# Pooling projection and w_pool folded into one matrix on chip

## The chip, the cores and the metric

One Trainium2 chip, eight cores, all running the same program on different tokens. Each core has 2,048 of the 16,384 tokens and works alone. The metric is the device time of the slowest core in microseconds. Each core has TensorE (PE in the profile, PEld for its weight loads), VectorE (DVE), ScalarE (ACT), GpSimd (POOL), SyncE (SP) and 16 DMA engines.

## The reference

The layer is a hybrid block: two gated token mixers side by side, then a gated feed-forward part with a short convolution. Only the first mixer matters here. With x of shape (2, 8192, 1024):

```python
h = rmsnorm(x, g_pre_mix[l]) * (1.0 + sc1) + sh1          # sc1, sh1 come from c @ w_ada
proj = h @ w_in[l]                                        # 1024 -> 6144
u_pool, u_x, u_b, u_c, z_a, z_b = split(proj)             # six times 1024 columns
pg = causal_multiscale_pool(u_pool)                       # windows 2, 4, 8, 16: mean(window) - u
y_a = einsum('bsgc,gcd->bsgd', pg, w_pool[l]) * pool_scale[l]   # 4 groups of 256 x 256
y_b = (u_b * causal_dwconv(u_c * u_x, conv_w[l], conv_b[l])) @ w_bout[l]
merged = sigmoid(z_a) * y_a + sigmoid(z_b) * y_b
x = x + gt1 * rmsnorm(merged @ w_o[l], g_post_mix[l])
```

Pooling acts along the tokens and w_pool along the channels of one group of 256, and each group has one window. So `pool(h @ w_in) @ w_pool` equals `pool(h @ (w_in @ w_pool))` for the pooled columns, up to rounding.

## The kernel before

Activations lie with the channel on the partitions: eight blocks of 128 channels, and tokens along the columns. A core goes twice through the whole layer, once for each group g of 1,024 tokens (with 17 tokens of halo, 1,041 columns), and cuts a group into three slices n of 357, 342 and 342 columns. One result tile is one PSUM bank: eight matmuls (one for each input block) of 342 or so columns. There are eight banks, handed out in turn by `take`, which makes TensorE wait until the bank's last content has been read.

Weights come through a ring of 13 slots of 512 KB in bf16. `ring_plan` lists every block in the order in which TensorE wants it, and block i goes into slot i mod 13. POOL issues these loads in that order, and each waits until the slot's last reader is through (`ring` in the POOL part). Loads convert f32 from memory to bf16. The three slices of the first x are on the same POOL queue. SP carries the later x and the results.

Each engine's instructions stand in one list, written by hand. For the first mixer the stages are these, where the names are those of the code:

- **ada**: products of w_ada with c, one column each; their results are added on DVE and give shift and scale. **ones**: sums of squares over the channels for the norm; `rs` on ScalarE makes the reciprocal root of them.
- **P**: the 1,024 pooled columns of w_in. In group 0 it starts before the shift is known, on h without it (`plain`). Two slices go first, then the third. ScalarE copies the results to U (`u_evac`).
- DVE makes the window sums out of U, scales and subtracts, and writes bf16 tiles PG (`window_part` in group 0, in two parts of the tokens, k = 0 for the first 699 columns and k = 1 for the rest; `window_sums` in group 1).
- **ZA**: the gate of the pooled branch. In group 0 it waits for the full h (`shifted`, `mask`), which needs ada 0 to 3 and the copy on line 1216. ScalarE takes the sigmoid of it (`sig_a`).
- **wp**: PG times w_pool, for each pair of channel blocks 12 matmuls; three pairs of them stand between the ZA tiles, the last one in the next stage. DVE multiplies the result by pool_scale and the sigmoid (`merge_a`).
- **UX, UC, UB**: the three projections of the convolution branch, with what follows from them.

## Time and profile before

| what | value |
|---|---|
| median of 3 runs | 1018.86 us (1017.8 to 1019.48) |
| time of the profiled execution | 1017.11 us |
| its span on the slowest core | 1015.5 us |
| spans of the eight cores | 1012.0 to 1015.5 us |
| TensorE busy | 967.4 us, 95% of the span |
| DVE, ScalarE, POOL busy | 67%, 52%, 9% |
| DMA on the ring's queue (q0) | 86.06 MB, 52.7% of 16 engines' span |

"Busy" is the time in which an engine has an instruction under way. The span runs from the first to the last instruction, and the execution's own time is 1.6 us longer than it. In rows of a timeline a bracket gives the idle time before the row's first instruction and who ended it. Durations of consecutive instructions of one engine overlap slightly, so the pace is read from the difference of starts.

### The profile page before, as it was taken

Reading aid. Unit: us, or ns where it says so; the run is one execution under the profiler, and the core shown is the slowest. Engines: PE = TensorE matmul, PEld = TensorE weight load, DVE = VectorE, ACT = ScalarE, POOL = GpSimd, SP = SyncE. Lnnn points to the kernel's source line nnn. Section 1 sums busy time; section 2 is a strip of 40 time slices with the busy share of each in tenths; the row PEclk is TensorE's granted clock in tenths of the full one; section 3 lists DMA queues with packets and bytes.
Section 4 is the critical chain, followed back from the end, with each engine's and each line's share of the span. In section 5 each row is a group of like instructions: output and inputs, shape, how many; then the busy total and the mean of one; then the engine's idle time right before and its main releaser. Section 6 shows DMA issues by size and latency. Waiting matters only on the chain.

```text
span 1015.5 us, 19907 instructions; the slowest of 8 cores (1012.0 to 1015.5 us)
## 1 busy us (share of the span) xinstructions
PE 967.4 (95%) x7030; PEld 649.8 (64%) x7030; DVE 679.4 (67%) x1020; ACT 527.8 (52%) x980; POOL 90.5 (9%) x175
## 2 busy tenths in 40 slices
PE   2799999999999999999999999999999999999994
PEld 1466666666666666666666666666666666666674
DVE  3589744536755998994378774453675599899146
ACT  2462222135577888864455322213557788885132
POOL 3020211100101011001010010000010100000000
PEclk9999999999999999999999999999999999999998
DMA  9999599901864776428489749450185463331226
GB/s 195 197 171 155 72 169 172 167 5 23 125 104 66 112 109 87 58 30 157 114 156 171 241 94 169 71 84 2 21 129 101 60 110 62 58 59 30 43 47 121
DMA packets 30336, 104.45 MB, mean 103 GB/s; under 512 B 3232, under 2 KB 7456, under 8 KB 28704
## 3 DMA queue, kind: packets, MB, share of 16 engines
q0 software_dynamic: 24336, 86.06, 52.7%
q1 hardware_dynamic: 5904, 17.12, 6.1%
q8 instruction: 59, 0.97, 0.4%
q14 instruction: 37, 0.30, 0.1%
HBM read 176.57 MB, written 8.39 MB: 182 GB/s over the span
## 4 chain that ended last, share of the span: by engine, by line
PE 87%; DVE 4%; DMA 4%; issue 2%; ACT 2%; DVEq 0%; POOL 0%; ACTq 0%; SPq 0%; POOLq 0%
PE ps L357 74%; PE ps L425 12%; DMA ring<-w_ada 2%; DMA aS<-xT 1%; DVE aG L996 1%; PE ps L365 1%; DVE aT L951 1%; DVE aS L1063 0%; DVE aS L1052 0%; DVE aG L1043 0%; ACT aH L626 0%; DVE aH L1126 0%; ACT L602 0%; ACT L649 0%; ACT aH L745 0%
## 5 line engine op out<-in xcount | busy, mean ns | idle before, releaser
L357 PE MATMUL ps<-aH,ring 128*128 128x342 bf16 (+1 forms) x4416 | 657.9, 309 | 7.2 <-ACT aH L739 3.1
L357 PEld LDWEIGHTS ps<-aH,ring 128*128 128x128 bf16 x4416 | 427.3, 97 | 223.4 <-issue 8.6
L425 PE MATMUL ps<-aG,ring 128*128 128x342 bf16 (+2 forms) x1166 | 154.9, 294 | 0.0
L425 PEld LDWEIGHTS ps<-aG,ring 128*128 128x128 bf16 x1166 | 108.5, 97 | 45.1
L357 PE MATMUL ps<-aG,ring 128*128 128x342 bf16 x768 | 119.0, 307 | 2.8 <-ACT aS L649 1.9
L357 PEld LDWEIGHTS ps<-aG,ring 128*128 128x128 bf16 x768 | 74.0, 97 | 41.1 <-issue 4.1
L661 ACT ACTIVATE aS<-ps 128x342 f32<-128x342 f32 x156 | 62.3, 453 | 29.5 <-PE ps L357 29.2
L1255 DVE TENSOR_TENSOR aS<-ps,aS 128x342 f32<-128x342 f32 (+1 forms) x48 | 24.7, 515 | 49.8 <-PE ps L357 49.6
L649 ACT ACTIVATE aS<-ps 128x342 f32<-128x342 f32 x48 | 20.9, 457 | 68.4 <-PE ps L357 64.9
L661 ACT ACTIVATE aG<-ps 128x342 f32<-128x342 f32 x108 | 43.9, 453 | 22.7 <-PE ps L357 22.4
L807 ACT ACTIVATE aS<-ps 128x342 f32<-128x342 f32 (+1 forms) x48 | 21.9, 456 | 62.7 <-PE ps L357 62.7
L1063 DVE TENSOR_TENSOR aS<-aS,aT 128x342 f32<-128x342 f32 (+1 forms) x88 | 44.3, 510 | 14.7 <-ACT aT L605 14.4
L1091 DVE COPY aS<-ps 128x342 f32<-128x342 f32 (+2 forms) x26 | 12.4, 478 | 57.5 <-PE ps L425 57.5
L812 ACT ACTIVATE aS<-aS,prm_s 128x1026 f32<-128x1026 f32 x16 | 19.9, 1242 | 59.3 <-DVE aS L1255 59.3
L1067 DVE SCALAR_TENSOR_TENSOR aX<-aS,der,aX 128x342 f32<-128x342 f32 (+1 forms) x88 | 49.3, 571 | 0.0
L1362 POOL DMA_DIRECT2D ring<-w_up x44 | 23.2, 528 | 274.4 <-PE ps L357 268.4
L1052 DVE TENSOR_TENSOR aS<-ps,aS 128x342 f32<-128x342 f32 x48 | 24.6, 512 | 34.3 <-PE ps L357 28.4
L1115 DVE SCALAR_TENSOR_TENSOR aS<-aS,prm_s 128x1024 f32<-128x1024 f32 x36 | 44.6, 1282 | 2.3 <-ACT aS L675 2.3
L1362 POOL DMA_DIRECT2D ring<-w_in x48 | 26.2, 554 | 207.9 <-PE ps L357 95.2
L1119 DVE SCALAR_TENSOR_TENSOR aS<-aS,prm_s 128x1024 f32<-128x1024 f32 x36 | 44.6, 1281 | 0.0
L357 PE MATMUL ps<-aH,ones 128*128 128x342 bf16 (+1 forms) x144 | 26.2, 329 | 18.5 <-ACT aH L626 17.3
L675 ACT ACTIVATE aS<-aS,prm_s 128x1024 f32<-128x1024 f32 x36 | 42.7, 1238 | 0.0
(92 smaller groups left out, 928.5 us busy)
## 6 DMA issues: line engine op xcount, KB each, us to landing
ring<-w_in POOLq DMA_DIRECT2D x48, 512.0 KB, 18.4
ring<-w_up POOLq DMA_DIRECT2D x44, 512.0 KB, 9.5
ring<-w_ada POOLq DMA_DIRECT2D x24, 512.0 KB, 22.1
ring<-w_down POOLq DMA_DIRECT2D x32, 352.0 KB, 5.2
yT<-aX SPq DMA_DIRECT2D x3, 1368.0 KB, 12.4
ring<-w_bout POOLq DMA_DIRECT2D x8, 512.0 KB, 12.5
ring<-w_o POOLq DMA_DIRECT2D x8, 512.0 KB, 7.9
aX<-xT POOLq DMA_DIRECT2D x2, 1368.0 KB, 24.0
```

What stands on the lines that cost most here:

```text
L357: m = e.matmul(ps[:, 0:cols], l, r, start=i == 0, stop=i == len(pairs) - 1)
L425: m = e.matmul(ps[:, 0:wide(n, XO)], wd(g, c, f), gb(f, n), start=f == 0, stop=f == NFF - 1)
L661: e.activation(part(RR[s][v], n, XM), bank("up", g, f, v, n)[:, 0:wide(n, XM)], AF.Copy).then_inc(*RE.on("up", g, f, v, n))
L675: e.activation(AA[f % 3][v][:, :], RR[RSLOT[f]][v][:, 2:2 + NO], AF.Identity, bias=prm(C_FB + ch), scale=prm(C_FW + 88 + ch)).then_inc(*A0 ...
L807: e.activation(part(UX[c % 2], n, XV), bank("ux", g, c, n)[:, 0:wide(n, XV)], AF.Copy).then_inc(*UXE.on("ux", g, c, n))
L1052: e.tensor_tensor(TMPB[i % 2][:, 0:w], bank("bo", g, n, c)[:, 0:w], SIGB[i % 4][:, 0:w], ALU.mult).then_inc(*BM.on("bo", g, n, c))
L1063: e.tensor_tensor(ov(c), ov(c), rst[:, 0:w], ALU.mult).then_inc(*ON.on(which, g, n, c))
L1067: e.scalar_tensor_tensor(x, ov(c - 1), der(scol + c - 1), x, ALU.mult, ALU.add).then_inc(*XR.on(which, g, n, c - 1))
L1115: e.scalar_tensor_tensor(a[:, :], r[:, 1:1 + NO], prm(C_FW + 44 + ch), a[:, :], ALU.mult, ALU.add).then_inc(*A1.on(g, f, v, 1))
L1119: e.scalar_tensor_tensor(a[:, :], r[:, 0:NO], prm(C_FW + ch), a[:, :], ALU.mult, ALU.add).then_inc(*A1.on(g, f, v))
L1255: e.tensor_tensor(part(VV[s], n, XV), bank("uc", g, c, n)[:, 0:wide(n, XV)], part(UX[s], n, XV), ALU.mult).then_inc(*VE.on("uc", g, c, n))
L1362: e.dma_start(out=RING[s][:, 0:cols], in_=dr[wname][b]).then_inc(*WL[s].on(tag, by=16))
```

## The change

Four new blocks of weights, w_pT, hold the pooled columns of w_in transposed (the transposition is a rearrangement of the input). Before P's tiles of a pair p, TensorE multiplies T(p) by w_pool: `fold(p)`, 16 matmuls of 256 columns into four full banks. ScalarE, and for two of the four pairs DVE as well, copy them as bf16 into a ring slot that no load fills. P reads its weights from there. SP writes each such slot to a buffer in memory, w_fold, and group 1 loads P's weights from it. The wp matmuls and their tiles are gone, and DVE's window sums go, as f32 in U itself, straight into the gate with the sigmoid, one instruction of 1,026 columns for each channel block.

Cut to its core; `ring_plan` first, then TensorE, ScalarE, DVE, POOL and SP.

```diff
     plan = [(("ada", j), "w_ada", j, 2048) for j in (4, 5, 6, 7)]
-    plan += [(("P", 0, p), "w_in", p, 2048) for p in range(4)]
+    plan.append((("WP",), "w_pool", 0, 2048))
+    for p in range(4):
+        plan += [(("T", p), "w_pT", p, 2048), (("P", 0, p), None, p, 2048)]
     plan += [(("ada", j), "w_ada", j, 2048) for j in range(4)]
...
-            plan.append((("P", g, p), "w_in", p, 2048))
-            if p == 1:
-                plan.append((("WP", g), "w_pool", 0, 2048))
-            plan.append((("ZA", g, p), "w_in", 16 + p, 2048))
+            plan.append((("P", g, p), "w_fold", p, 2048))
+            plan.append((("ZA", g, p), "w_in", 12 + p, 2048))
...
+            def fold(p):
...
+                loaded(("T", p))
+                t, w = RING[slot["T", p]], RING[slot["WP",]]
+                for i in range(4):
+                    ps = take("fold", p, i)
+                    for k in range(2):
+                        for j in range(2):
+                            lo = 1024 * j + 128 * (2 * i + k)
+                            m = e.matmul(ps[:, 256 * k:256 * k + 256], t[:, lo:lo + 128],
+                                         w[:, 256 * (2 * p + j):256 * (2 * p + j) + 256], start=j == 0, stop=j == 1)
...
             ones(1, 0, 0)
-            ones(1, 0, 1)
             e.wait_ge(*CT.at("ctb"))
             for j in range(4, 8):
                 ada(j)
+            ones(1, 0, 1)
...
                             proj("P", g, 2 * p, n, 0)
                             proj("P", g, 2 * p + 1, n, 0)
+                            if n == 0 and p < 3:
+                                fold(p + 1)
...
-                        if p < 3:
-                            wp(g, p)
...
-                if c >= 3:
-                    e.wait_ge(*MG.at("wp", g, c - 3, n))
+                k = 6 if g == 0 else 3
+                if c >= k and n == 0:
+                    e.wait_ge(*MG.at("a", g, c - k))
...
+                if k == 0:
+
+                    e.tensor_tensor(TC[s][:, :], src[:, XM:XM + CW], TAB[:, (1 + p) * CW:(2 + p) * CW],
+                                    ALU.mult).then_inc(*PL.on(g, c, "few"))
+                    e.wait_ge(*PL.at(g, c, "few"))
+                    e.tensor_tensor(U[c][:, 0:CW], TC[s][:, :], U[c][:, XM:XM + CW],
+                                    ALU.subtract).then_inc(*PL.on(g, c, "first"))
+                    e.wait_ge(*PL.at(g, c, "first"))
+                    first += CW
+                e.scalar_tensor_tensor(U[c][:, first - XM:hi - XM], src[:, first:hi], 1.0 / w, U[c][:, first:hi],
+                                       ALU.mult, ALU.subtract).then_inc(*PGR.on(g, c, k))
...
+                    e.scalar_tensor_tensor(MRG[:, c * NM:(c + 1) * NM], U[c][:, 0:NM], prm(C_PSC + c),
+                                           siga(g, c)[:, :], ALU.mult, ALU.mult).then_inc(*MG.on("a", g, c))
...
+                if wname is None:
+                    return
                 if i >= NSLOT:
-                    e.wait_ge(*FULL.at(*final_group(plan[i - NSLOT][0])))
+                    old = plan[i - NSLOT][0]
+                    e.wait_ge(*FULL.at(*final_group(old)))
+                    if old[0:2] == ("P", 0):
+                        e.wait_ge(*WST[old[2]].at())
...
+            e.wait_ge(*HA.at(1, 0, 0))
+            for p in range(4):
+                e.wait_ge(*WFA.at("fold", p, 2 if p < 2 else 3))
+                if p < 2:
+                    e.wait_ge(*WFD.at("fold", p, 3))
+                e.dma_start(out=dr["w_fold"][p], in_=RING[slot["P", 0, p]][:, :]).then_inc(*WST[p].on(by=16))
```

How this moves instructions is seen at three places. On TensorE, from the last ada product before P (the lines of `e.matmul` in `ada`) to P's first tile; `ring` is a weight slot, `aH` holds h. Before:

```order
L365 MATMUL ps<-ctb,ring 128x1 [waits s_ring3]
L365 MATMUL ps<-ctb,ring 128x1 x15
L357 MATMUL ps<-aH,ring 128x357 [waits s_h_first_act,s_h_first_dve,s_ring4]
L357 MATMUL ps<-aH,ring 128x357 x15
L357 MATMUL ps<-aH,ring 128x342 [waits s_h_first_act,s_h_first_dve,s_rs_ln]
```

Now:

```order
L371 MATMUL ps<-ctb,ring 128x1 [waits s_ring3]
L371 MATMUL ps<-ctb,ring 128x1 x15
L363 MATMUL ps<-aH,ones 128x342 [waits s_sq_act,s_sq_dve]
L363 MATMUL ps<-aH,ones 128x342 x7
L406 MATMUL ps<-ring 128x256 [waits s_ring4,s_ring5]
L406 MATMUL ps<-ring 128x256 x7
L406 MATMUL ps<-ring 128x256 [waits s_rs_ln]
L406 MATMUL ps<-ring 128x256 x3
L406 MATMUL ps<-ring 128x256 [waits s_ct]
L406 MATMUL ps<-ring 128x256 x3
L363 MATMUL ps<-aH,ring 128x357 [waits s_h_first_act,s_h_first_dve,s_fold_act,s_fold_dve,s_ct]
```

The sum of squares of x1 comes behind the ada products, and P's first tile waits for both copies of fold(0).

On DVE, the end of the window sums ahead of the ada sums (`mod<-ps`); `aG` holds U and the partial sums. Before, the last ones are sum(3) of the first part and the short second parts of 0 and 1:

```order
L996 TENSOR_TENSOR aG<-aG 128x698 [waits s_u]
L996 TENSOR_TENSOR aG<-aG 128x696 [waits s_pool]
L1007 TENSOR_TENSOR aS<-aG,tab_s 128x17 [waits s_pool]
L1009 SCALAR_TENSOR_TENSOR aT<-aG 128x667
L1012 TENSOR_TENSOR aT<-aS,aG 128x17 [waits s_pool]
L996 TENSOR_TENSOR aG<-aG 128x356 [waits s_u]
L1001 SCALAR_TENSOR_TENSOR aT<-aG 128x342 [waits s_pool]
L996 TENSOR_TENSOR aG<-aG 128x356 [waits s_u]
L1001 SCALAR_TENSOR_TENSOR aT<-aG 128x342 [waits s_pool]
L978 TENSOR_TENSOR mod<-ps,prm_s 128x2 [waits s_full] x4
```

Now sum(6), with four adds, is the last one ahead of them:

```order
L1029 SCALAR_TENSOR_TENSOR aG<-aG 128x667 [waits s_pool]
L1016 TENSOR_TENSOR aG<-aG 128x698 [waits s_u]
L1016 TENSOR_TENSOR aG<-aG 128x696 [waits s_pool]
L1016 TENSOR_TENSOR aG<-aG 128x692 [waits s_pool]
L1016 TENSOR_TENSOR aG<-aG 128x684 [waits s_pool]
L1022 TENSOR_TENSOR aS<-aG,tab_s 128x17 [waits s_pool]
L1025 TENSOR_TENSOR aG<-aS,aG 128x17 [waits s_pool]
L1029 SCALAR_TENSOR_TENSOR aG<-aG 128x667 [waits s_pool]
L997 TENSOR_TENSOR mod<-ps,prm_s 128x2 [waits s_full] x4
```

Sums 4, 5 and 6 of the first part now stand ahead of the ada sums, the two short ones behind, and the scaled subtraction carries a wait of its own.

On POOL, the ring behind the first four ada blocks. Before:

```order
L1362 DMA ring<-w_in 128x2048 x2
L1366 DMA aX<-xT 128x2736
L1362 DMA ring<-w_in 128x2048 x2
L1362 DMA ring<-w_ada 128x2048 x4
L1362 DMA ring<-w_in 128x2048
L1362 DMA ring<-w_pool 128x2048 [waits s_full]
```

Now, with x1 as the first row:

```order
L1372 DMA aX<-xT 128x2736
L1368 DMA ring<-w_pool 128x2048
L1368 DMA ring<-w_pT 128x2048 x2
L1372 DMA aX<-xT 128x2736
L1368 DMA ring<-w_pT 128x2048 x2
L1368 DMA ring<-w_ada 128x2048 [waits s_full] x4
L1368 DMA ring<-w_in 128x2048 [waits s_full] x2
L1368 DMA ring<-w_in 128x2048 [waits s_full,s_fold_st0]
L1368 DMA ring<-w_ada 128x2048 [waits s_full]
L1368 DMA ring<-w_ada 128x2048 [waits s_full,s_fold_st1]
L1368 DMA ring<-w_in 128x2048 [waits s_full]
L1368 DMA ring<-w_ada 128x2048 [waits s_full,s_fold_st2]
```

The third ZA block (`s_fold_st0`) and three later ones wait for a store of SP as well, and everything behind them on POOL waits with them.

## Rows read from the trace of the kernel before

**Rows 1.** The page's first part: busy time, share of the span and instructions of each engine.
```profile
PE 967.4 (95%) x7030; PEld 649.8 (64%) x7030; DVE 679.4 (67%) x1020; ACT 527.8 (52%) x980; POOL 90.5 (9%) x175
```

**Rows 2.** Waits of TensorE, whole span: us in total, times, longest us.
```profile
PE ps L357 <- ACT aH L626: 17.3, 2, 15.5
...
PE ps L357 <- DVE aG L1043: 2.1, 2, 1.6
```

**Rows 3.** Timeline of TensorE, 0 to 170: start us, us, instructions, idle before.
```profile
15.46 2.54 PE L357 MATMUL ps<-aH,ones 128*128 128x357 bf16 x8 [15.46 <-ACT aH L626]
...
28.85 0.57 PE L365 MATMUL ps<-ctb,ring 128*128 128x1 bf16 x16 [2.51 <-DMA ring<-w_ada]
32.51 11.54 PE L357 MATMUL ps<-aH,ring 128*128 128x357 bf16 x64 [3.09 <-ACT aH L739]
...
66.06 4.82 PE L357 MATMUL ps<-aH,ring 128*128 128x342 bf16 x32 [0.40 <-DVE aH L974]
...
73.43 1.91 PE L357 MATMUL ps<-aT,ring 128*128 128x342 bf16 x12
75.17 7.14 PE L357 MATMUL ps<-aH,ring 128*128 128x342 bf16 x48
82.15 1.91 PE L357 MATMUL ps<-aT,ring 128*128 128x342 bf16 x12
...
88.00 4.82 PE L357 MATMUL ps<-aH,ring 128*128 128x342 bf16 x32 [1.61 <-DVE aG L1043]
...
102.81 0.94 PE L365 MATMUL ps<-ctb,ring 128*128 128x1 bf16 x32
103.61 7.16 PE L357 MATMUL ps<-aH,ring 128*128 128x344 bf16 x48
```

**Rows 4.** The same timeline in group 1's P and gates, 545 to 615.
```profile
553.62 14.24 PE L357 MATMUL ps<-aH,ring 128*128 128x342 bf16 x96
```

**Rows 5.** Stretches: length, busy time of each engine (instructions), PEclk, DMA share, GB/s.
```profile
35.00:36.00 1.00, 1.00 (x5) 0.46 (x4) 0.00 (x0) 0.47 (x1) 0.00 (x0) 1.00 0.95 289
70.00:80.00 10.00, 9.77 (x68) 6.33 (x67) 9.26 (x19) 5.59 (x12) 0.53 (x1) 1.00 1.06 173
120.00:130.00 10.00, 10.00 (x84) 6.79 (x82) 5.19 (x9) 2.61 (x4) 1.07 (x2) 1.00 1.02 153
```

**Rows 6.** Timeline of DVE, 0 to 150.
```profile
17.01 1.79 DVE L921 TENSOR_TENSOR aH<-aX 128x342 bf16<-128x342 f32 x4 [2.88 <-DMA aX<-xT]
19.76 7.02 DVE L964 TENSOR_TENSOR aS<-aX,aT 128x357 f32<-128x357 f32 x16 [0.96 <-ACT aT L605]
...
38.78 0.89 DVE L996 TENSOR_TENSOR aG<-aG 128x698 f32<-128x698 f32 x1 [6.12 <-ACT aG L632]
39.77 0.18 DVE L1007 TENSOR_TENSOR aS<-aG,tab_s 128x17 f32<-128x17 f32 x1
39.86 0.85 DVE L1009 SCALAR_TENSOR_TENSOR aT<-aG 128x667 bf16<-128x667 f32 x1
40.62 0.17 DVE L1012 TENSOR_TENSOR aT<-aS,aG 128x17 bf16<-128x17 f32 x1
...
62.51 0.15 DVE L1216 COPY ctf<-mod 128x1 f32<-128x1 f32 x1
```

**Rows 7.** Timeline of ScalarE, 0 to 150.
```profile
21.48 0.55 ACT L602 ACTIVATE aT<-ps,epsb 128x342 f32<-128x342 f32 x1 [1.82 <-PE ps L357]
22.12 0.49 ACT L605 ACTIVATE aT<-aT 128x342 f32<-128x342 f32 x1
30.11 3.92 ACT L739 ACTIVATE aH<-aS,der 128x357 bf16<-128x357 f32 x8 [7.51 <-DVE der L1194]
```

**Rows 8.** The page's groups: busy us, mean ns of one, idle before, releaser.
```profile
L1091 DVE COPY aS<-ps 128x342 f32<-128x342 f32 (+2 forms) x26 | 12.4, 478 | 57.5 <-PE ps L425 57.5
```

**Rows 9.** DMA issues, 985 to 1016 (KB, us to landing), and all loads of w_in.
```profile
yT<-aX SPq DMA_DIRECT2D x1, 1368.0 KB, 6.7
...
DMA to landing us min/median/max: 6.2/18.4/51.3
```

More of the change, by code:

```diff
@@ L305, in emit @@
         UE, PL, PGR, SG, MG = sem("u"), sem("pool"), sem("pg"), sem("sig"), sem("mrg")
+        WFA, WFD = sem("fold_act"), sem("fold_dve")
+        WST = [sem(f"fold_st{p}") for p in range(4)]
         UXE, VE, AC, CV, QE = sem("ux"), sem("v"), sem("acc"), sem("conv"), sem("q")
@@ L313, in of_dn, with by_dve, of_fold @@
             return FEA if (x[1] + x[2]) % 2 == 0 else FED
-        FREED = {"ada": CT, "ss": RSX, "p": UE, "za": SG, "wp": MG, "ux": UXE, "uc": VE, "ub": QE, "zb": SG,
+        def by_dve(p, i):
+            return p < 2 and i % 2 == 1
+        def of_fold(p, i):
+            return WFD if by_dve(p, i) else WFA
+        FREED = {"ada": CT, "ss": RSX, "p": UE, "za": SG, "ux": UXE, "uc": VE, "ub": QE, "zb": SG,
                  "bo": BM, "wo": OE, "up": RE}
@@ L379, in proj @@
                 if n == 0 and c % 2 == 0:
-                    loaded((kind, g, c // 2))
+                    if kind == "P" and g == 0:
+                        e.wait_ge(*WFA.at("fold", c // 2, 2 if c < 4 else 3))
+                        if c < 4:
+                            e.wait_ge(*WFD.at("fold", c // 2, 3))
+                    else:
+                        loaded((kind, g, c // 2))
                 name = (kind.lower(), g, n, c) if kind == "ZB" else (kind.lower(), g, c, n)
                 run(name, wide(n, first), [(wt((kind, g, c // 2), k, c % 2), hv(k, n, first)) for k in range(8)])
-            def wp(g, p):
+            def fold(p):
                 if p == 0:
-                    loaded(("WP", g))
-                e.wait_ge(*PGR.at(g, 2 * p))
-                e.wait_ge(*PGR.at(g, 2 * p + 1))
-                for mm in range(2):
-                    for n in range(NTILE):
-                        run(("wp", g, 2 * p + mm, n), wide(n, XM),
-                            [(wt(("WP", g), 2 * p + kk, mm), part(pg(g, 2 * p + kk), n, XM)) for kk in range(2)])
+                    loaded(("WP",))
+                loaded(("T", p))
[7 more added lines that the diff above has]
+                                         w[:, 256 * (2 * p + j):256 * (2 * p + j) + 256], start=j == 0, stop=j == 1)
+                    m.then_inc(*FULL.on("fold", p, i))
             def bo(g, n, c):
@@ L636, in sig_a, with fold_evac @@
                 e.wait_ge(*FULL.at("za", g, c, n))
-                if c >= 3:
-                    e.wait_ge(*MG.at("wp", g, c - 3, n))
-                w = wide(n, XM)
-                e.activation(SIGA[3 * (c % 3) + n][:, 0:w], bank("za", g, c, n)[:, 0:w],
+                k = 6 if g == 0 else 3
+                if c >= k and n == 0:
+                    e.wait_ge(*MG.at("a", g, c - k))
+                e.activation(part(siga(g, c), n, XM), bank("za", g, c, n)[:, 0:wide(n, XM)],
                              AF.Sigmoid).then_inc(*SG.on("za", g, c, n))
+            def fold_evac(p):
+                for i in range(4):
+                    if not by_dve(p, i):
+                        e.wait_ge(*FULL.at("fold", p, i))
+                        e.activation(RING[slot["P", 0, p]][:, 512 * i:512 * i + 512], bank("fold", p, i)[:, :],
+                                     AF.Copy).then_inc(*WFA.on("fold", p, i))
             def sig_b(g, n, c):
@@ new lines, in window_sums, with fold_evac @@
+                e.scalar_tensor_tensor(U[c][:, first - XM:hi - XM], src[:, first:hi], 1.0 / w, U[c][:, first:hi],
+                                       ALU.mult, ALU.subtract).then_inc(*PGR.on(g, c, k))
+            def fold_evac(p):
+                for i in (1, 3):
+                    e.wait_ge(*FULL.at("fold", p, i))
+                    e.tensor_copy(RING[slot["P", 0, p]][:, 512 * i:512 * i + 512],
+                                  bank("fold", p, i)[:, :]).then_inc(*WFD.on("fold", p, i))
@@ L1197, in _ @@
             plain(0)
+            norm_first(1)
+            fold_evac(0)
+            e.wait_ge(*XN.at(1, 0, 1, NCH - 1))
             plain(1)
+            fold_evac(1)
             for g in range(NG):
```

191 lines of the change are left out of this document (74 added, 117 removed).

## The prediction

> **What bounds the kernel now.** I read the busy shares first, then the waits of TensorE, then the timeline of the first 110 us engine by engine. TensorE is busy for 967 of 1015.5 us [rows 1], so outside its first 32 us the time is the number of its instructions times their pace. Its waits show the exception: 17.3 of the idle microseconds belong to the first squares of x, and only 2.1 us in the whole run to DVE's merge of the pooled branch [rows 2]. So the change has two sides, both read from TensorE's timeline: matmuls that go away, and where the gates (the ZA projections) and UX start. Before, P (the pooled projection) starts at 32.51, the gates at 66.06 and UX at 103.61 [rows 3].
>
> **What goes away.** A w_pool product of one pair of blocks is 12 matmuls, 73.43 to 75.17, 1.74 us [rows 3]. There are eight. Three stand in the first group's gates, whose length is now 103.61 − 66.06 = 37.55 us. Without them that stage is four times 48 matmuls (75.17 to 82.15, 6.98 us), two times 32 one-column matmuls (102.81 to 103.61, 0.80) and 0.25 us of rest: 29.8 us, 7.8 us less, DVE's 2.1 us of stalls included. One stands in UX: −1.74. Four are in the second group, where TensorE runs without a gap [rows 4]: −6.96. In the second group DVE stays clear of the path: a merge is then two instructions of 1026 columns instead of six of 342, which lasts no longer, and ScalarE writes each channel into an area of its own, so the wait for a free U goes. Sum of gains 16.5 us.
>
> **The head, up to P.** The ring's 512 KB blocks stream in at 173 GB/s, 3.0 us each [rows 5]; one slice of x runs at 289 GB/s, 4.9 us. Before, x0, x1 and four ada blocks are in at 28.85, when the last ada product starts [rows 3]. Now the same bytes come as x0, ada, x1, so x1 is in at 28.85; w_pool and T0 follow: 28.85 + 2 × 3.0 = 34.9. From x1 on I follow DVE, whose order now has the squares of x1 ahead of the ada sums. Squares 1.79 (30.7) [rows 6], ada sums, DERS and the release 1.0 (31.7), ScalarE's plain(0) 4 × 0.49 = 2.0 (33.8), rs(1) 1.1 (34.9) [rows 7], DVE's norm_first(1) 8 × 0.44 = 3.5 (38.4) [rows 6], two evictions of 512 columns. The nearest row for those is a copy of 342 columns at 0.478 [rows 8]; with the columns 0.65, two of them 1.3, so P can start at 39.8. TensorE's fold(0) is 16 matmuls of 256 columns. By columns they take 16 × 0.109 = 1.74 us at the pace of the 342-column ones, and twice that, 3.5, at the pace of the first ones in the trace (eight of 357 columns in 2.54 us). At the slow pace fold ends at 38.5, so DVE sets the time. P starts at 39.8, against 32.51: +7.3. Bounds: 37.5 (warm fold, ScalarE's eviction last) to 42 (T0 3 us late).
>
> **From P to the gates.** P itself is unchanged, and three folds of 1.75 us stand in it. T1 (38), x2 (43), T2 (46) and T3 (49) are in before TensorE needs them at 43, 47, 50 and 57. P's first 64 matmuls took 11.4 us where 9.4 would do at the later pace; behind a fold that has warmed TensorE I count 1 us of these 2. Block column 2, second slice, is then full at 39.8 + 1.0 + 2.38 + 1.75 + 2.33 + 2.38 + 1.75 + 1.16 = 52.5, and TensorE would be through P and its four ada blocks at 77.1.
>
> DVE is not. It now does seven window sums of the first 699 columns ahead of the ada sums, where before it did four and two short ones. From the rows: an add with its wait 0.99, then TC 0.09, the scaled subtraction 0.76, the 17 columns 0.09 [rows 6]. In the new order each of the last three waits for the one before: 0.27 + 0.27 + 0.76, so 0.37 more per sum (a dependent small instruction starts 0.10 after the other's end). That gives 2.3, 3.3, 4.25 and 5.3 us for windows of 2, 4, 8 and 16. Sum(2) waits for ScalarE's eviction at 53.1; then 3.3 (56.4), norm_first(2) 3.5 (59.9), plain(2) 1.3 (61.2), sum(3) 3.3 (64.5), sums 4 and 5 8.5 (73.0), sum(6) 5.3 (78.3), ada sums 0.4: the copy that releases h stands at 78.7. Before, it started at 62.51, 3.55 us ahead of the gates; so the gates start at 82.2, against 66.06: **+16.2**. TensorE sits idle for 5.1 us there. DVE's later work of the stage (seven last parts, the eighth sum, eight merges: 34 us from 84.7) ends near 117, when UX and UC have just begun, and no bank waits for it.
>
> **The ring behind the stores.** SP writes the four folded blocks out only when ScalarE has h of the first slice, some 0.85 us before the gates start; call that moment HA. ZA2, ada9, ada10 and UX0 are loaded into slots that hold folded blocks, and POOL issues in order, so the stream stands still from ZA1 (about 68) until the first store is through. No trace row has a bf16 store. The nearest, a y store of 1368 KB that lands in 6.7 us [rows 9] with no other load, gives 4.6 for 512 KB if the bytes beyond a fixed part go at its pace; a landing in full, 6.7, is the other end. The shortest landing of a ring block is 6.2 us [rows 9]. ZA2 is in at HA + 0.1 + 4.6 + 0.2 + 6.5 + 0.6 (other stores) = HA + 12.0; it is wanted at HA + 0.85 + 14.2 = HA + 15.0. UX0 is six blocks later. At 3.2 us (between 173 GB/s and the 153 GB/s of a restart [rows 5]) it is in at HA + 31.2, wanted at HA + 30.6: +0.6. Bounds 0 and +8 (store 6.7, three stores beside ZA2 3 us more, blocks 3.6).
>
> **The sum.** +16.2 − 7.8 − 1.74 − 6.96 + 0.6 = +0.3. Against the profiled execution's 1017.1 us that is 1017.4. This execution lies 1.75 us under the median of the runs, 1018.9, so in terms of the median it is 1019.2; I say 1019.
>
> **The clock in the gap.** The first matmuls of the trace and of P, each behind a TensorE that was mostly waiting, run at half the later pace, which is the 1.2 GHz level, while the granted-clock column shows 1.00 there [rows 3, 5]. What a gap of 5 us does to a TensorE that was busy before is in no row; behind one of 1.61 us, ahead of 88.00, the pace is full [rows 3]. If the clock falls in the gap, the gates' first matmuls cost about the same 2 us as P's did. The Trainium skill, TensorE: Matmul & The Clock Gate, part 1, says that an idle TensorE goes back to the half clock and gets the full one back by being active. No row here shows it behind a gap of that length. By this rule the gap costs those 2 us, which would cover the ring's 0.6; without it nothing.
>
> **Rivals.** A, forecast (0.31): the numbers above, 1019.2. B, a shorter head (0.23): fold and P run warm, the three small DVE instructions overlap as they did, the ring is in time: −1.0 − 2.6 − 0.6 = −4.2, so 1015. For it: each is a short step inside bounds; against it: dependence gaps of 0.1 us stand all over rows 6. C, the slower one (0.25), is the ring: the stream that waits for the first store never catches up before UX. It decides from the point at which the first store takes over 5 us or a block over 3.2 us. Half its bound, 0.3 + 5 = +5.3, is 1024; in full 1027. For it: 153 GB/s at the restart; against it: after UX0 five blocks (16 us) serve 22 us of matmuls, so the loss is paid once. D, the clock (0.21): −0.3 + 2.0 = +1.7, 1020.6. That the change does not do what it says I leave out: the fold's matmuls are in the program.
>
> **How the numbers follow.** Below 0.2% (2 us) I call it no change, which is about what this kernel's measurement can tell. Faster: B and the low edge of A, 0.26. Slower: C, and the upper part of D, 0.37. Same 0.37. The range takes B's far side and most of C: 1013.5 to 1026; A alone is 1017 to 1021.
>
> **What would show it.** Right: UX starts near 112, TensorE has a gap of 4 to 6 us before the gates that ends at DVE's copy of mod, P starts near 40, the second group's P-and-gates stage is 7 us shorter, ZA2 and UX0 cause waits under 1 us. Wrong in the head: P before 38 or after 42. Wrong in DVE's sums: no gap before the gates. Wrong in the ring: TensorE waiting for the DMA of ZA2, ada10 or UX0. Wrong on the clock: the gates' first 16 matmuls at 0.29 us each instead of 0.146.

## The result: 0.25% slower, inside the range and on the far side of the forecast

| | before | changed |
|---|---|---|
| median | 1019.41 us | 1021.42 us |
| ratio, 95% interval | | 1.0025 (1.0015 to 1.0034) |
| time of the profiled execution | 1017.11 us | 1022.17 us |
| its span | 1015.5 us | 1020.6 us |

The forecast was 1019.2 us and "no change"; the time fell inside the range, but the difference is just beyond the 0.2% that I had called no change. Of the nine executions of each kernel, one showed a lower granted clock on the cores of a die and took longer (1050 and 1200 us); the ratios in this document leave such executions out, the medians count them. A second measurement of the same pair on another chip came out the same way (1.0031, further down). The changed kernel is slower, though TensorE has less to do. The first part of its page, to be held against [rows 1], is:

```profile
PE 965.1 (95%) x6998; PEld 648.3 (64%) x6998; DVE 678.7 (66%) x992; ACT 535.3 (52%) x992; POOL 89.2 (9%) x174
```

TensorE has 32 instructions fewer, but its busy time fell by only 2.3 us. Eight w_pool products at 1.74 us less four folds at 1.75 us should have made 7 us. Most of the difference is matmuls that took twice as long as usual, the first fold's (3.57 us against 1.75) and the gates' first ones, as rows below show. TensorE's waits, whole span (us in total, times, longest), answer [rows 2]:

```profile
PE ps L363 <- ACT aH L638: 15.3, 3, 14.7
PE ps L363 <- DVE aH L941: 6.2, 1, 6.2
PE ps L363 <- DVE aH L993: 5.4, 1, 5.4
...
PE ps L406 <- DMA ring<-w_pT: 1.7, 1, 1.7
PE ps L363 <- DMA ring<-w_in: 1.6, 1, 1.6
```

The wait for DVE's merge has gone. In its place stand a wait of 5.4 us for DVE's masked h (L993) and one of 1.6 us for a weight block of w_in. Where they stand is told by the timeline of TensorE, core 0, the counterpart of [rows 3] (start us, us, instructions, idle before and who ended it):

```profile
30.93 2.44 PE L363 MATMUL ps<-aH,ones 128*128 128x342 bf16 x8 [6.17 <-DVE aH L941]
35.10 3.57 PE L406 MATMUL ps<-ring 128*128 128x256 bf16 x16 [1.73 <-DMA ring<-w_pT]
39.72 4.73 PE L363 MATMUL ps<-aH,ring 128*128 128x357 bf16 x16 [1.05 <-DVE ring L1035]
44.28 1.91 PE L406 MATMUL ps<-ring 128*128 128x256 bf16 x16
...
74.73 3.65 PE L363 MATMUL ps<-aH,ring 128*128 128x342 bf16 x24
83.80 23.39 PE L363 MATMUL ps<-aH,ring 128*128 128x342 bf16 x144 [5.42 <-DVE aH L993]
107.03 0.94 PE L371 MATMUL ps<-ctb,ring 128*128 128x1 bf16 x32
107.83 7.15 PE L363 MATMUL ps<-aH,ring 128*128 128x342 bf16 x48
114.81 0.94 PE L371 MATMUL ps<-ctb,ring 128*128 128x1 bf16 x32
117.35 7.16 PE L363 MATMUL ps<-aH,ring 128*128 128x344 bf16 x48 [1.59 <-DMA ring<-w_in]
```

P starts at 39.72, the gates at 83.80 behind a gap of 5.42 us, and UX at 117.35 behind a wait for its weights. Before, UX started at 103.61, so the stages up to UX cost 13.74 us more. From UX to the end it is 903.2 us, against 1015.5 − 103.61 = 911.9, which is 8.7 us less. The balance, +5.0, is the difference of the two spans. In the second group the matmuls run on without a gap, as they did in [rows 4]; the row is the one of P and the gates with what follows:

```profile
546.79 134.50 PE L363 MATMUL ps<-aH,ring 128*128 128x342 bf16 x920 [1.36 <-ACT aG L643]
```

The gates' first matmuls are slow. Stretches of core 0 (length, busy time and instructions of each engine, PEclk, DMA share, GB/s), from the start of the gates on:

```profile
83.80:86.00 2.20, 2.20 (x8) 1.16 (x9) 2.20 (x8) 2.20 (x6) 0.00 (x0) 0.50 0.94 372
86.00:88.00 2.00, 2.00 (x8) 1.05 (x7) 1.79 (x6) 2.00 (x5) 0.98 (x2) 0.50 1.01 397
88.00:90.00 2.00, 2.00 (x13) 1.26 (x12) 1.90 (x3) 1.97 (x3) 1.05 (x3) 0.88 0.88 236
90.00:94.00 4.00, 4.00 (x30) 2.69 (x28) 3.48 (x7) 2.33 (x6) 2.07 (x5) 1.00 0.84 96
```

Eight matmuls in 2.0 us, where 30 in 4 us follow later: the granted clock is 0.50, the 1.2 GHz level, for the first 4.2 us behind the gap, and 0.88 in the mean of the 2 us after that. The same rows show what else happens there. The four stores of the folded blocks run at nearly 400 GB/s, and while they do, the weight stream stands still. The queue of POOL has the reason in one row (idle before in the bracket):

```profile
87.02 0.53 POOL L1368 DMA_DIRECT2D ring<-w_in  x1 [25.05 <-DMA w_fold<-ring]
```

It had stood for 25.05 us, until the first store was through.

DVE's own timeline has the chain that ends the gap, the counterpart of the copy in [rows 6]:

```profile
74.54 3.83 DVE L1016 TENSOR_TENSOR aG<-aG 128x698 f32<-128x698 f32 x4
78.47 0.17 DVE L1022 TENSOR_TENSOR aS<-aG,tab_s 128x17 f32<-128x17 f32 x1
78.75 0.18 DVE L1025 TENSOR_TENSOR aG<-aS,aG 128x17 f32<-128x17 f32 x1
79.03 0.85 DVE L1029 SCALAR_TENSOR_TENSOR aG<-aG 128x667 f32<-128x667 f32 x1
79.80 0.35 DVE L997 TENSOR_TENSOR mod<-ps,prm_s 128x2 f32<-128x2 f32 x4
80.26 0.15 DVE L1220 COPY ctf<-mod 128x1 f32<-128x1 f32 x1
```

From the copy of mod in the last row ScalarE makes h (80.56, 2.41 us), DVE masks it (83.14), and the gates start at 83.80. The four rows above the ada sums are window sum 6, 5.26 us in length, about as long as the gap. It doesn't feed the gates. It only stands ahead of what does. That suggested the first experiment.

Of the 17.7 us by which the gates start later than before, P's later start is 7.2, the three folds inside P are 5.2, and 5.0 is the gap (5.42 against 0.40).

### The profile page after: what moved, and what is told of

Its sections match the earlier page's. It is cut to its first block, busy times and chain, and to the rows that moved or that the text cites. A ratio compares the mean times of both kernels' runs of the same rounds, so it can differ in the third digit from the quotient of the medians.

```text
span 1020.6 us, 19740 instructions; the slowest of 8 cores (1018.4 to 1020.6 us)
## 1 busy us (share of the span) xinstructions
PE 965.1 (95%) x6998; PEld 648.3 (64%) x6998; DVE 678.7 (66%) x992; ACT 535.3 (52%) x992; POOL 89.2 (9%) x174
## 2 busy tenths in 40 slices
DMA packets 30767, 106.01 MB, mean 104 GB/s; under 512 B 3280, under 2 KB 7504, under 8 KB 29136
## 4 chain that ended last, share of the span: by engine, by line
PE 82%; DMA 6%; DVE 5%; issue 4%; ACT 2%; POOL 0%; DVEq 0%; SPq 0%; ACTq 0%; POOLq 0%
PE ps L363 70%; PE ps L440 11%; DMA aX<-xT 2%; DMA ring<-w_in 2%; DVE aG L1016 1%; DMA aS<-xT 1%; DMA w_fold<-ring 1%; DVE aS L983 1%; PE ps L371 0%; DVE aS L1115 0%; DVE aS L1063 0%; PE ps L406 0%; DVE aS L1119 0%; ACT aH L638 0%; DVE aG L1316 0%
## 5 line engine op out<-in xcount | busy, mean ns | idle before, releaser
L1016 DVE TENSOR_TENSOR aG<-aG 128x698 f32<-128x698 f32 (+11 forms) x60 | 52.8, 880 | 5.0 <-ACT aG L643 1.2
L724 ACT ACTIVATE aS<-ps 128x342 f32<-128x342 f32 (+2 forms) x27 | 11.5, 427 | 59.9 <-PE ps L440 59.9
## 6 DMA issues: line engine op xcount, KB each, us to landing
ring<-w_up POOLq DMA_DIRECT2D x44, 512.0 KB, 10.1
```

The costliest lines, as they stand in the source:

```text
L1016: e.tensor_tensor(dst[:, lo:hi], src[:, lo:hi], src[:, lo - sh:hi - sh], ALU.add).then_inc(*PL.on(g, c, k, st))
```

## Experiments

My theory after the result: the change is worth 16.5 us of TensorE, as predicted, and gives it back in the first 120 us. The later P and the folds belong to the change as it is; beyond them stand three mechanisms that could be moved, (1) DVE's window sums queued ahead of the ada sums, (2) the clock that falls in the gap they open, (3) the stream of weights held behind the stores. The rival: the gates' slow start is due to the stores, which take the memory and the rings' time at the same moment, and not to the gap. Ratios are to the kernel before on the same chip. The first four kernels ran on one chip, where before took 1018.97 us.

**Sum 6 behind the gates' h.** On DVE:

```diff
                     window_sums(g, 5, 0)
-                    window_sums(g, 6, 0)
                     for j in range(4):
                         ada(j)
...
                     window_sums(g, 1, 1)
+                    window_sums(g, 6, 0)
                     window_sums(g, 7, 0)
```

> The changed kernel, with DVE's sum(6) of the first 699 columns moved from ahead of the ada sums to behind the two short sums. Theory 1 (DVE's sums hold the gates, and TensorE's clock falls in the gap of 5.4 us they cause): the copy of mod comes at about 75.4 instead of 80.3 and the gates start at 78.9 instead of 83.8, without a gap over 1 us, with the granted clock at 1.00 where it was 0.50. Theory 2 (the ring behind the stores is the next bound, since SP's stores hang on h of the first slice): UX0 lands a fixed time behind that, so the 2.4 us of clock do not come through; UX starts at about 112.4, with 3 to 4 us of wait for w_in, and the kernel is 4.9 us faster than the changed one (1016.5 where that has 1021.4). If the ring is not the bound, 7.3 us faster (1014). Rival (something else, e.g. ScalarE's h, holds the gates): less than 2 us.

Measured: 1018.65 us, ratio 0.9996 (0.9987 to 1.0005). Against the changed kernel's ratio that is 3.0 us, where 4.9 were expected. The gap is gone on every core (0.40 or 0.41 us, as in [rows 3]) and the gates start 3 to 7 us sooner, at 76.8 to 79.6. But part of it is lost again where the stream of weights hasn't caught up. TensorE of core 5, the slowest:

```profile
103.67 7.15 PE L363 MATMUL ps<-aH,ring 128*128 128x342 bf16 x48 [1.77 <-DMA ring<-w_in]
110.65 0.94 PE L371 MATMUL ps<-ctb,ring 128*128 128x1 bf16 x32
114.51 3.88 PE L363 MATMUL ps<-aH,ring 128*128 128x344 bf16 x13 [2.92 <-DMA ring<-w_in]
```

Its two waits for w_in are 4.7 us. The 13 matmuls of the last row take 3.88 us, twice their usual time; on seven cores of eight UX's first 48 took 8.8 us or more instead of 7.16. On four cores DVE's ada sums stopped TensorE ahead of UX as well, for 0.4 to 1.6 us. So the gap's cause is shown (sum 6's place), and the ring stops TensorE next on every core: the blocks of w_in are wanted earlier and aren't there. That this is due to the stores, which still wait for h, is told by the next two kernels.

**Stores as soon as the last block is folded.** On SP:

```diff
-            e.wait_ge(*HA.at(1, 0, 0))
+            e.wait_ge(*WFA.at("fold", 3, 3))
```

> The changed kernel, with SP's four stores of the folded blocks released by the last eviction of fold(3), at about 61 us, instead of h of the first slice, at 83. Theory 2 (ring behind the stores): the 1.6 us wait of UX goes, and the gates start as before at 83.8 behind the same gap: 1.6 us faster than the changed kernel (1019.8). Rival: the stores take DMA time from ada 0 to 3, w_in's ZA blocks come late and the gap grows: no change or slower.

Measured: 1020.47 us, ratio 1.0012 (1.0004 to 1.0021), by ratio 1.3 us less than the changed kernel (1.6 expected). The stores are issued at 62 us, no wait for w_in is left, and from the gates' start to UX it takes 31.5 to 31.8 us on all cores, where the changed kernel took 32.4 to 33.6. The gap stays at 5.43, and so does the slow start. TensorE of core 4:

```profile
84.38 23.09 PE L363 MATMUL ps<-aH,ring 128*128 128x342 bf16 x144 [5.43 <-DVE aH L993]
```

And its stretch (columns as above):

```profile
84.40:88.00 3.60, 3.60 (x13) 1.88 (x14) 3.50 (x11) 3.60 (x9) 0.00 (x0) 0.50 1.04 135
```

Here the stores are long issued and the DMA moves 135 GB/s, and the clock is at 0.50 all the same.

**Both.** The two edits together.

> Both edits. Theories 1 and 2 together: gates at 78.9, clock at 1.00, no wait for w_in: UX starts at about 108.5 instead of 117.35, 8.8 us faster than the changed kernel (1012.6), and 6 to 7 us faster than before. If one of the theories is wrong, less by its share.

Measured: 1015.35 us, ratio 0.9963 (0.9951 to 0.9976). This beats both kernels. Alone the edits stand at 1018.65 and 1020.47; together they are 3.3 and 5.1 us below these. They help each other: with sum 6 moved alone, part of the gain went into waits for w_in, and the early stores remove these. Against the changed kernel's ratio it is 6.3 us, where 8.8 were expected. What is missing is a wait ahead of UX, for DVE's ada sums, which four cores showed with sum 6 moved alone and now all eight show. TensorE of core 2:

```profile
101.41 7.15 PE L363 MATMUL ps<-aH,ring 128*128 128x342 bf16 x48
110.17 0.94 PE L371 MATMUL ps<-ctb,ring 128*128 128x1 bf16 x32 [1.61 <-DVE mod L997]
110.97 8.82 PE L363 MATMUL ps<-aH,ring 128*128 128x344 bf16 x48
```

What DVE of the same core does until the wait ends:

```profile
107.47 1.28 DVE L1044 SCALAR_TENSOR_TENSOR aG<-aG,prm_s,aT 128x1026 bf16<-128x1026 f32 x1
108.67 1.28 DVE L1044 SCALAR_TENSOR_TENSOR aG<-aG,prm_s,aQ 128x1026 bf16<-128x1026 f32 x1
109.87 0.22 DVE L997 TENSOR_TENSOR mod<-ps,prm_s 128x2 f32<-128x2 f32 x2
```

The ada products at 110.17 go into banks that hold the ones before, ready since 101.4. DVE frees these with 0.22 us of work, but it stands behind 8.5 us of sums and merges. UX behind this wait took 8.82 us, not 7.16, on three cores of eight: the clock fell once more.

**Work in the gap.** To separate the clock from everything else, early stores, the gap left as it is, and 82 matmuls of 128 constant columns put in it; their results go to a free bank and nobody reads them:

```diff
+                            if p == 0 and n == 0:
+                                e.wait_ge(*UE.at("p", 0, 4, 2))
+                                spare = PS[len(groups) % 8]
+                                for _ in range(82):
+                                    e.matmul(spare[:, 0:128], ONES[:, :], ONES[:, :], start=True, stop=True)
```

> The changed kernel with the early stores, and 82 matmuls of 128 constant columns (4.6 us, their result is read by nobody) in the gap before the gates, which keeps its length. Clock theory: the granted clock stays at 1.00, the first 144 matmuls of the gates take 20.9 us instead of 23.4, and the kernel is 1.6 + 2.4 = 4.0 us faster than the changed one (1017.4), 2.4 us faster than the one with early stores alone. Rival (the slow pace at the gates' start comes from the loads and stores that run there, 370 to 400 GB/s, not from the gap): the pace stays slow, no gain over the early stores alone.

Measured: 1018.8 us, ratio 0.9995 (0.9986 to 1.0005), 1.7 us faster than the same kernel without them (2.4 expected). Core 4, to be held against the two rows of the kernel with early stores:

```profile
79.06 4.74 PE L496 MATMUL ps<-ones 128*128 128x128 bf16 x82
84.66 4.82 PE L363 MATMUL ps<-aH,ring 128*128 128x342 bf16 x32 [0.86 <-DVE aH L998]
```

The stretch behind it:

```profile
84.70:88.00 3.30, 3.30 (x23) 2.19 (x24) 3.19 (x9) 3.30 (x8) 0.00 (x0) 1.00 1.00 143
```

The gates start at the same time (84.66 against 84.38), with the same DMA traffic (143 against 135 GB/s), and run at the full clock: 23 matmuls in 3.3 us against 13 in 3.6. From the gates to UX it is 29.9 us on every core, against 31.5 to 31.8. So an idle TensorE is what lowers the clock here, the price is 1.6 to 1.9 us, and the rival falls. The half pace itself costs more, 2.3 us in the changed kernel (23.23 us for 144 matmuls, against three times 6.98 at the full pace), but it hides 0.4 us of waiting between the first tiles, which comes in at the full clock. The Trainium skill, TensorE: Matmul & The Clock Gate, part 1, says that the full clock is taken away from an idle TensorE and comes back with activity; this case agrees, with granted clocks of 0.50 behind the bare gap and 1.00 behind the filled one.

**The ada sums further forward.** The next four kernels ran on a second chip, where before took 1020.28 us. On top of both edits, DVE adds ada 8 and 9 one pair of blocks sooner:

```diff
-                        if p == 2:
+                        if p == 1:
                             ada(8)
                             ada(9)
```

> The changed kernel with sum(6) later and early stores, and with DVE's additions of ada 8 and 9 moved from behind the third pair of merges to behind the second. In the run with both edits TensorE waited 1.6 us for these sums ahead of ada 10, and the first 48 matmuls of UX behind it took 8.8 us instead of 7.2, at a granted clock of 0.50. Theory: one cause, so both go: UX starts 1.6 us sooner, its first 48 matmuls take 7.2 us, 3.2 us faster than the run with both edits (1012.1 where that had 1015.35), 0.7% faster than before. Rival 1: the wait alone goes (1.6 us) and the clock falls anyway, because of the one-column ada products. Rival 2: DVE is behind there and its window sums hold UC's banks instead: under 1 us.

Measured: 1018.48 us, ratio 0.9981 (0.9973 to 0.999); a miss, as 0.993 was expected. The wait of 1.6 us ahead of UX is gone and UX starts 29.94 us behind the gates on every core. But the wait has moved to the next ada products, inside UX, and grown. Core 3:

```profile
110.10 7.16 PE L363 MATMUL ps<-aH,ring 128*128 128x344 bf16 x48
119.49 0.54 PE L371 MATMUL ps<-ctb,ring 128*128 128x1 bf16 x16 [2.23 <-DVE mod L997]
119.89 12.32 PE L363 MATMUL ps<-aH,ring 128*128 128x344 bf16 x72
```

These want the banks that the sums of ada 10 and 11 free, which stand behind the last merge. The 72 matmuls took 12.32 us instead of 10.65, on all eight cores: 2.23 of waiting cost 3.9.

**A warmer head.** The same, and 50 and 24 matmuls of constant columns ahead of fold(0):

```diff
+            for _ in range(50):
+                e.matmul(spare[:, 0:128], ONES[:, :], ONES[:, :], start=True, stop=True)
...
+            for _ in range(24):
+                e.matmul(spare[:, 0:128], ONES[:, :], ONES[:, :], start=True, stop=True)
                     fold(0)
```

> The run before this one, with matmuls of constant columns, read by nobody, in TensorE's two idle stretches ahead of fold(0): 50 of 128 columns behind the last ada product, 24 behind the sum of squares of x1. Clock theory: P's first 16 matmuls, 4.7 us in the changed kernel where 2.4 would do, are slow because TensorE had been waiting; with the filler they take 2.4, fold(0) 1.8 instead of 3.6. P still starts near 39.7, since DVE's evictions behind norm_first(1) set that. All 2.3 us come through to the gates: 2.3 us faster (1009.8 where the run before it has 1012.1). Rival: DVE's chain is pinned by norm_first(2) or the landing of x2, so P's faster start is lost in a longer wait at the gates: under 0.7 us.

Measured: 1017.76 us, ratio 0.9977 (0.9968 to 0.9986), 0.7 us below the kernel without them, where 2.3 were expected; the two intervals overlap. The time of the slowest core hides what the single cores show. Without the added matmuls P's first 16 ran at the full pace (2.60 us) on one core of eight, with them on six. Core 0 and core 2:

```profile
39.87 2.60 PE L363 MATMUL ps<-aH,ring 128*128 128x357 bf16 x16 [2.38 <-DVE ring L1041]
```

```profile
40.95 4.86 PE L363 MATMUL ps<-aH,ring 128*128 128x357 bf16 x16 [1.20 <-DVE ring L1041]
```

And the stretch of core 2 behind the second row's start:

```profile
40.95:45.60 4.65, 4.64 (x16) 2.37 (x17) 0.98 (x4) 1.11 (x3) 0.00 (x0) 0.50 1.01 180
```

The granted clock is 0.50 here. So it is, where P starts, on six cores of the kernel before; only its cores 2 and 6, of which I had read the second, show 1.00 at the same pace. Core 0 of the kernel before:

```profile
33.00:35.00 2.00, 2.00 (x8) 1.03 (x7) 0.00 (x0) 0.88 (x2) 0.00 (x0) 0.50 1.00 318
```

So the slow pace in the head is the half clock. Its price can be read from single cores. From P's start to the gates it is 36.9 us on all seven cores of the two kernels where P starts at the full pace, and 38.5 to 39.2 on the nine others: 1.5 to 2.3 us, just what the 16 matmuls take longer. The kernel gained little because two cores still started P at the half clock, among them core 2, the slowest of the profiled execution. Why these two did is open: core 2 had idled for 1.20 us ahead of P, and core 0 for 2.38.

**No fold at all.** What does the fold cost in the head? P reads the pooled columns of w_in, in both groups; fold, its evictions, the stores and w_pool are out. This kernel leaves out the product with w_pool:

```diff
-    plan.append((("WP",), "w_pool", 0, 2048))
...
-        plan += [(("T", p), "w_pT", p, 2048), (("P", 0, p), None, p, 2048)]
+        plan += [(("P", 0, p), "w_pin", p, 2048)]
...
-                    fold(0)
```

> The changed kernel without the fold: P's weights are the pooled columns of w_in, loaded as before in both groups; no w_pool, no transposed blocks, no evictions, no stores. The product with w_pool is left out of the computation. It prices the head: P starts at about 33.7 (plain(0) behind x1, 33.5) instead of 39.8, three folds of 1.75 us less, no ring wait. DVE's sum(2) starts about 11.4 us sooner and so do the gates, with their gap and clock loss unchanged: UX at about 104.3, 13 us faster than the changed kernel (1008.4). If DVE's chain is pinned elsewhere (x2's landing, norm_first(2)), 8 to 10 us.

Measured: 1016.58 us, ratio 0.9969 (0.9959 to 0.9979). That is 0.56% less than the changed kernel's ratio, some 5.7 us, where removing 7 us of matmuls and letting P start 6 us sooner had promised 13. P starts at 33.8 to 35.7, but the gap ahead of the gates grew. TensorE of core 1:

```profile
79.43 22.65 PE L361 MATMUL ps<-aH,ring 128*128 128x342 bf16 x144 [7.17 <-DVE aH L980]
```

Against 83.80 the gates win 4.4 us. DVE's first window sum starts at 44.94 on this core, 3.7 us sooner than in the changed kernel (48.61), and that, not the 7 us of the folds, makes most of it. In the head DVE's chain sets the time, and TensorE's work costs only as much as it delays that chain.

**The kernel before, once more.** One execution on the second chip, to see how far its stages move.

> The kernel before, unchanged, for a second profile. The first one was at 1017.1 us where its runs have a median of 1019. Theory: the 2 us lie in the head (the landing of the first blocks) or in the waits for the streamed x at the end of group 0, where cores differ already; the stretch from UX to the end otherwise as before, 909.5 to 912 us on the cores.

Measured: 1019.38 us. P at 32.4 to 34.0, gates at 66.1 to 67.7, UX at 103.6 to 105.3, as in [rows 3], but 911.6 to 912.8 us from UX to the end on all cores. In the first profile only two cores had over 911, and six had 909.3 to 910.3. So the first profile is a low sample, as its 1017.11 against a median of 1019.41 also says, and a pair of spans exaggerates: +5.1 us, where the medians differ by 2.0 and the ratio makes it 2.5. Where the 2 us go, the waits tell only in part. The one expected, for the squares of a streamed x at the start of group 1, comes and goes: in the first profile the two cores with over 911 us have it (1.8 and 1.0 us). The rest stays open.

**All ada sums forward.** This kernel and the two behind it ran on a third chip. On top of the kernel with ada 8 and 9 forward:

```diff
                     for p in range(4):
+                        if p == 3:
+                            ada(10)
+                            ada(11)
                         merge_a(g, p)
...
-                    ada(10)
-                    ada(11)
```

> The kernel with sum(6) later, early stores and the sums of ada 8 and 9 sooner, and now also those of ada 10 and 11 ahead of the last pair of merges. With 8 and 9 alone, the wait and the half clock did not go but moved: TensorE waited 2.2 us for ada 10's sum ahead of ada 12, and the 72 matmuls behind took 12.3 us instead of 10.65. Theory D (DVE is behind by some 8 us at UX, but TensorE needs of it only the freed banks; with the sums of ada out of the queue none is missing): no wait ahead of ada 12, UX's first 120 matmuls at full pace, 3.9 us faster than the version with 8 and 9 alone (0.9943 of before, against 0.9981). Rival (DVE's backlog is itself the bound): the wait moves again, to UC's banks or the first UB, and under 1.5 us are gained.

Measured: 1011.82 us against 1016.93, ratio 0.9950 (0.9938 to 0.9963), near the 0.9943 expected. Core 4, the slowest:

```profile
79.73 4.82 PE L363 MATMUL ps<-aH,ring 128*128 128x342 bf16 x32 [0.40 <-DVE aH L993]
84.78 16.46 PE L363 MATMUL ps<-aH,ring 128*128 128x342 bf16 x112 [0.24 <-issue]
101.08 0.94 PE L371 MATMUL ps<-ctb,ring 128*128 128x1 bf16 x32
101.88 7.15 PE L363 MATMUL ps<-aH,ring 128*128 128x342 bf16 x48
108.87 0.94 PE L371 MATMUL ps<-ctb,ring 128*128 128x1 bf16 x32
109.67 7.16 PE L363 MATMUL ps<-aH,ring 128*128 128x344 bf16 x48
116.67 0.54 PE L371 MATMUL ps<-ctb,ring 128*128 128x1 bf16 x16
117.07 10.65 PE L363 MATMUL ps<-aH,ring 128*128 128x344 bf16 x72
```

No gap over 0.4 us from the gates on, and every matmul here at the full pace. DVE is still merging until 119 us, and nobody waits for that. The same work as in the changed kernel, with five calls on DVE in other places and one wait of SP changed, is 0.5% faster than before instead of 0.25% slower.

**Both, once more**, beside it on the same chip, so that the ada sums' share is read without another chip between.

> The version with sum(6) later and early stores once more, on the chip of the two above, since runs of different calls were on different chips (before 1018.97 there, 1020.28 in the second). Ratio to before 0.996 to 0.998; the version with all ada sums sooner at least 1.6 + 1.7 = 3.3 us under it if theory D holds.

Measured: 1014.39 us, ratio 0.9976 (0.9967 to 0.9986), so the ada sums are worth 2.6 us, not the 3.3 or more expected. The waits are 1.6 and 0.47 us; the clock fell behind the first on one core of eight here, on three of eight in the first run of the same kernel.

**No fold, relieved.** All ada sums forward and no fold, again without the product with w_pool:

```diff
-                    fold(0)
...
+                        if p == 3:
+                            ada(10)
+                            ada(11)
```

> The run above without the fold (P's weights loaded from w_in in both groups, the product with w_pool left out of the computation). Without the fold alone the changed kernel gained only 4.8 us of the 13 that TensorE's own instructions gave, because DVE's sums had no gap from 45 us on and held the gates, with a gap of 7.2 us on TensorE. With sum(6) out of that chain the gates start at P's end or at DVE's copy of mod, 5.3 us earlier than there: about 73.5. Theory: the fold's price with DVE relieved is what it adds to DVE's and TensorE's path there, 5 us against the run above. Rival: DVE's whole work up to the last merge bounds UX, so the price is 3.7 us or less (what DVE starts earlier).

Measured: 1006.7 us, ratio 0.9900 (0.9886 to 0.9913), 5.1 us below the kernel with the fold (5 expected). That is what the fold costs once the rest of the head is relieved; even there the gates wait 1.9 us for DVE.

**The changed kernel, once more**, on yet another chip:

> The changed kernel, unchanged, timed and profiled once more. The first pair of profiles puts the two kernels 5.1 us apart (spans 1015.5 and 1020.6), the timed runs 2.5 us (ratio 1.0025). Theory: the first profile of before was of an execution some 2 us under its usual time (its second profile had UX to the end at 912 us on every core, the first at 910 on six of eight), so the true difference is near 2.5 to 3.5 us: ratio 1.0015 to 1.0035, gates near 83.5 with the gap of 5.4 us, UX near 116.5. Rival: the difference is 5 us and the first timing was low: 1.004 or more.

Measured: 1023.94 us against 1020.3, ratio 1.0031 (1.0019 to 1.0042), inside what was expected. The gap is 5.42 to 5.44 on all cores. From the start of the gates' 144 matmuls to the ada products behind them it is 22.7 to 23.3 us, where it is 21.35 at the full clock; all cores wait 1.3 to 1.9 us for UX's block.

From the gates' start to UX the runs line up by mechanism:

| kernel | gap before, us | gates to UX, us | what is in it |
|---|---|---|---|
| changed (first profile) | 5.4 | 32.4 to 33.6 | clock and ring |
| sum 6 later | 0.4 | 32.7 to 34.9 | ring, on four cores DVE's ada sums |
| stores early | 5.4 | 31.5 to 31.8 | clock |
| both | 0.4 | 31.7 to 31.8 | DVE's ada sums |
| stores early, gap filled | 0.9 | 29.9 | nothing |
| all ada sums forward | 0.4 | 29.9 | nothing |

## Why the prediction came out as it did

By its own steps, in its own order:

- **What goes away: right, the exact figure by luck.** From UX to the end −8.7 us, the −1.74 and −6.96 counted. TensorE's busy time there fell by 8.1 us (891.9 to 883.9); the rest is a balance of waits, in which the one for the streamed x, 1.8 us before and 0.5 now, differs most. The gates' stage without extras is 29.94 us against 29.8 worked out.
- **The head: right.** P at 39.72 (39.8), fold(0) at the slow pace (3.57 against 3.5), DVE's two evictions 1.37 (1.3), and DVE, not TensorE, ending the wait.
- **P's first matmuls: mis-sized.** I counted 1 us for the slow pace, since the fold would have warmed TensorE. The first 16 took 39.72 to 44.28, 4.56 us instead of 2.43, so 2.1 us, and all of it reached the gates, which start 44.1 us behind P here. On three cores of the same execution P did start at the full pace, behind the same idle 1.05 us, and there it is 42.0 us (42.4 worked out). Core 4:

```profile
40.53 2.60 PE L363 MATMUL ps<-aH,ring 128*128 128x357 bf16 x16 [1.05 <-DVE ring L1035]
```

That is 1.1 of the 1.6 us by which the copy of mod (80.26 against 78.7) and the gates (83.80 against 82.2) came late. What decides whether the fold's work is enough is open.
- **The chain of sums and the gap: right in mechanism and size.** 2.31 us from sum to sum for window 2 (2.3), 5.26 for window 16 (5.3), the gap 5.42 (5.1).
- **The clock in the gap: chosen wrong.** The likeliest case had no price for it, and its rival 2.0 us. It cost 23.23 us for the gates' first 144 matmuls (83.80 to 107.03) against 21.35 behind the filled gap (84.66 to 106.01), 1.9 us. The rival's size was right. I gave it 0.21 because no row showed a gap of that length behind busy work; but the half pace of the first matmuls in [rows 3] behind an idle TensorE did bear on it, and deserved more, all the more as six other cores of the same profile show a granted clock of 0.50 there.
- **That the clock would cover the ring: wrong.** Prediction: the slow gates give the blocks more time, so one loss hides the other. Measured: 1.9 and then 1.59 us of waiting, the sum of both. ZA2 was in time (no wait before it), but UX's block came 3 us later, relative to h, than worked out: it was wanted at 115.61, 31.8 us behind the gates' start, and came at 117.2. It wasn't the first store, which was through 3.9 us after its issue (4.6 worked out), but mostly the stream's restart. ZA2 landed 10.1 us after its issue at 87.0 (7.1 worked out), and the six blocks to UX0 took 20.1 us (19.2). From 90 to 94 us the DMA moved 96 GB/s, where I had counted on 153. That figure came from [rows 5] at 120 to 130 us, but before, the stream restarts at 113 us, and the stretch behind that shows what a restart costs:

```profile
114.00:116.00 2.00, 2.00 (x16) 1.32 (x15) 1.90 (x4) 0.91 (x2) 1.81 (x5) 1.00 0.73 94
```

In the terms of the sum the ring was +0.6 and, with the clock's cover, nothing; it was +1.6.

The sum: 0.3 predicted. Add 1.6 for the gates' late start, 0.1 for the stage, 1.9 for the clock, and 1.6 − 0.6 for the ring, and that makes 4.9, against 1020.6 − 1015.5 = 5.1 measured. Since the profiled execution of before was a low one, 2.0 us remain between medians, and 2.5 by ratio. So it is in part luck that the time came out near the forecast: the steps missed by 4.8 us between the profiles. All the misses had one sign, and three of them were losses that I took to be covered or softened by something else.

The case that came true is no single one of mine: the forecast's head, rival D's clock and a small part of rival C's ring, together. One slip is in the working itself: half of C's bound of 8 is 4 and not 5, which makes C 1023 and not 1024.

## What to carry to other kernels

Taking matmuls away from TensorE pays only where TensorE is the bound. In a start-up stage, look first at which queue releases the next stage, and price the new work there: here the head gave back all of 16.5 us of gain, 5.4 of them in a gap that DVE's order made, and moving five calls of it and one wait turned a loss of 0.25% into a gain of 0.5%. Small instructions that free a bank or finish a condition go ahead of long ones that nobody waits for; a store that frees a slot goes out as soon as its data is there. Add losses up unless a row shows that one hides the other, and when a wait opens on TensorE, count its length and, as a risk, up to 2 us of half clock.

## What the runs showed of the hardware

- A gap of 5.4 us behind dense matmuls brought the granted clock to 0.50 on all eight cores in every run that had it, and cost 1.4 to 2.0 us on top of itself (22.7 to 23.4 us for the gates' 144 matmuls against 21.35, from start to start); the gap of 7.2 us cost 1.0 to 1.6 (22.35 to 22.94).
- Shorter waits did it as well where they stood next to one-column ada products, but not always. Behind the wait of 1.6 us UX took 8.8 us instead of 7.2 on three cores of eight in one run and on one core in the next. Behind 2.2 us inside UX it happened on all eight. In the changed kernel the wait for w_in ahead of UX did it on one core in the first profile (1.80 us) and on three in the second (1.73 to 1.93). With sum 6 later one of 0.84 us did it on one core, and waits of 2.00 and 1.73 us on another did not. In the fold's absence a plain wait of 1.9 us ahead of the gates left the clock alone (4.82 us for 32 matmuls). What decides between these I can't tell.
- In the head, TensorE runs at half pace, and the granted-clock column doesn't always say so. Where P starts in the kernel before, it shows 0.50 on six cores and 1.00 on two that start at the same pace; in the changed kernel it shows 1.00 on all eight, with 16 matmuls in 4.73 us on core 0 and in 2.60 on core 4. There only the time of a matmul tells.
- The four stores of 512 KB ran at 372 to 397 GB/s together, where loads that convert f32 to bf16 run at 173 GB/s [rows 5]. Issued among such loads, at 62 us, they took 15.1 us to land instead of 6.0 (medians of the four).
